# Two-layer encoder: expert weights laid out by the host in units freed one by one, four-expert rounds at both ends, input projection chunk by chunk, layers written out, second norm's factor behind the router

### Which function is being tuned?

```python
h = rms_norm(x, attn_norm[l])
mq, mkv, mkr, sq, sk, sv, dq, dk, dv = split(h @ w_in[l])      # w_in: 1024 x 2080
x = x + concat(mla(...), swa(...), diff(...)) @ w_out[l]       # w_out: 1024 x 1024
t = rms_norm(x, ffn_norm[l])
g_logits = t @ w_rg + b_rg                                     # 4 groups, top 1
e_logits = t @ w_re + b_re                                     # 8 experts a group, top 2 inside the group
for e in range(32):                                            # F = 256
    x = x + ((silu(t @ w_gate[e]) * (t @ w_up[e]) * comb[:, e:e+1]) @ w_down[e])
```

### Which lines change?

The host lays the experts' weights out as ring units: units 0 to 3 of a round hold two of the eight k-chunks of gate and up of all four experts, units 4 and 5 hold one half of the output columns of the down weights of all four. Each unit is one transfer of 2.10 MB, waited for by itself and freed by itself. `QUAD` reorders the rounds, so that the wide ones are rounds 1, 3 and 5. Gate and up go chunk by chunk over all four experts; the down product goes half by half; in the last round the scatter of the first half stands ahead of the second half's product. From round 1 on, `prepare` for the next round stands ahead of gate and up, with a second `hTg` buffer. The input projection runs chunk by chunk over six products in five waited parts. x itself is turned for the router and picked; the factor `rs` is applied to the logits, to Silu's argument (`slot_rs`) and, through `wts`, to the combining weight. The loop over the layers is written out. `const` is loaded behind the second part of `w_in`, and the final gain behind `w_out`.

```diff
+QUAD = (2, 0, 3, 1, 4, 7, 5, 6)
...
-    if i in WIDE:
-        return (2 * i, 2, PAIR_SLOTS) if i < 2 else (4 + NE, 2, PAIR_SLOTS)
-    return 4 + 4 * i, 4, ONE_SLOTS
+    e = QUAD[i]
+    if wide(i):
+        return (2 * e, 2, PAIR_SLOTS) if e < 2 else (4 + NE, 2, PAIR_SLOTS)
+    return 4 + 4 * e, 4, ONE_SLOTS
 def wide(i):
-    return i in WIDE
+    return QUAD[i] in WIDE
+
+
+def gu_bank(i, which):
+    return 6 + (which if wide(i) else i % 2)
...
+IN_PARTS = ((0, 1), (1, 2), (2, 4), (4, 6), (6, 8))
...
+def expert_units(w_gate, w_up, w_down):
+
+    quads = list(QUAD)
+    out = np.empty((L, NIT, 6, P, UNIT), np.float32)
+    g, u = (w.reshape(L, NIT, 4, 4, 2, P, F)[:, quads] for w in (w_gate, w_up))
+    d = w_down.reshape(L, NIT, 4, 2, P, 2, 512)[:, quads]
+    for n, e in enumerate(ORDER):
+        for v, w in ((0, g), (1, u)):
+            out[:, :, 0:4].reshape(L, NIT, 4, P, 2, 4, 2, F)[:, :, :, :, :, n, v] = w[:, :, e].transpose(0, 1, 2, 4, 3, 5)
+        out[:, :, 4:6].reshape(L, NIT, 2, P, 4, 2, 512)[:, :, :, :, n] = d[:, :, e].transpose(0, 1, 4, 3, 2, 5)
+    return out.reshape(L * NIT, 6, P, UNIT)
...
-            sp.dma_start(x[:, :, :], x_d).then_inc(s["x_landed"], 16)
+            for tt in range(TT):
+                sp.dma_start(x[:, tt, :], x_d[:, tt, :]).then_inc(s["x_landed"], 16)
+
+            def unit_load(l, n):
+
+                sp.dma_start(ring[:, BUF[n] * UNIT:(BUF[n] + 1) * UNIT], w_units[l * NIT + n // 6, n % 6]).then_inc(landed[BUF[n]], 16)
             def pass_loads(l, before, first):
                 for n in range(NUNIT):
-                    i, j = n // 6, n % 6
-                    held = [m for m in range(n) if BUF[m] == BUF[n]]
-                    if held:
-                        sp.wait_ge(s["freed"], FREED * before + FREED + freed_by(held[-1]) + 1)
-                    elif first:
+                    held = held_by(n)
+                    if held is None and first:
                         sp.wait_ge(s["freed_attn"], 4 * l + (1, 1, 1, 1, 1, 2, 3, 3, 4)[BUF[n]])
                     else:
-                        sp.wait_ge(s["freed"], FREED * before + freed_by(last_unit(BUF[n])) + 1)
-                    if j < 4:
-                        e = l * NE + 4 * i + ORDER[j]
-                        sp.dma_start(unit_gu(n)[:, 0, :], dyn(gate_d, e)).then_inc(landed[BUF[n]], 16)
-                        sp.dma_start(unit_gu(n)[:, 1, :], dyn(up_d, e)).then_inc(landed[BUF[n]], 16)
-                    else:
-                        for c in range(2):
-                            e = l * NE + 4 * i + ORDER[2 * (j - 4) + c]
-                            sp.dma_start(unit_down(n, c), dyn(down_d, e)).then_inc(landed[BUF[n]], 16)
-
-            with sp.Fori(0, L) as l:
+                        sp.wait_ge(s["freed"], FREED * before + (last_unit(BUF[n]) + 1 if held is None else FREED + held + 1))
+                        past(sp)
+                    unit_load(l, n)
+
+            for l in range(L):
                 before = sp.snap(passes)
...
+                for n, (k0, k1) in enumerate(IN_PARTS):
+                    for b in range(k0 * IN_W // UNIT if n == 0 else (k0 * IN_W - 1) // UNIT + 1, (k1 * IN_W - 1) // UNIT + 1):
                         unit_empty(b)
-                    src = win_d[bass.ds(l, 1), :, k, :].rearrange("a p n -> (a p) n")
-                    sp.dma_start(win[:, k, :], src).then_inc(s["landed_in_lo" if k < 4 else "landed_in_hi"], 16)
-                sp.dma_start(wq, dyn(wuq_d, l)).then_inc(s["landed_uq"], 16)
-                sp.dma_start(wkv, dyn(wukv_d, l)).then_inc(s["landed_ukv"], 16)
+                    sp.dma_start(ring[:, k0 * IN_W:k1 * IN_W], w_in[l, :, k0 * IN_W:k1 * IN_W]).then_inc(landed_in[n], 16)
+                    if l == 0 and n == 1:
+                        sp.dma_start(cst[:, N_HEAD:N_CONST], const[:, N_HEAD:N_CONST]).then_inc(s["const_landed"], 16)
+                sp.dma_start(wup, w_up[l]).then_inc(s["landed_up"], 16)
                 for b in (6, 7):
                     unit_empty(b)
-                past(sp)
-                for m in range(4):
-                    sp.dma_start(wout[:, m, :, :], wout_part(l, m)).then_inc(s["landed_wo"], 16)
+                    sp.dma_start(ring[:, b * UNIT:(b + 1) * UNIT], w_out[l, :, (b - 6) * UNIT:(b - 5) * UNIT]).then_inc(s["landed_wo"], 16)
+                if l == 0:
+                    with nc.allow_non_contiguous_dma("one row for every partition"):
+                        sp.dma_start(g_fin[:, :], final_norm.rearrange("(a n) -> a n", a=1).broadcast_to([P, D])).then_inc(s["fin_landed"], 16)
                 pass_loads(l, before, True)
...
                 for k in range(KD):
+                    if k % 4 == 0 and which == 0 and l == 0:
+                        pe.wait_ge(s["x_landed"], 32)
+                    elif k % 4 == 0 and which == 0:
+                        pe.wait_ge(s["x_act" if tt == 0 else "x_dve"], 2 * l - 1 + k // 4)
+                    elif k % 4 == 0:
+                        pe.wait_ge(s["x_mixed"], 4 * l + 2 * tt + k // 4 + 1)
+                    t = pe.transpose(ps[:, 2 * tt + k // 4, (k % 4) * P:(k % 4 + 1) * P], x[:, tt, k * P:(k + 1) * P], ident)
                     if k % 4 == 3:
                         t.then_inc(s["hT_ps"], 1)
+            def prepare(q, i):
                 pe.wait_ge(s["pick_ready"], q + 1)
                 for tt in range(TT):
+                    mm = pe.matmul(ps[:, 4, 256:261], pick[:, tt, :], comb[:, tt, QUAD[i], :],
                                    start=(tt == 0), stop=(tt == TT - 1))
                 mm.then_inc(s["comb_ps"], 1)
                 for bank, k0 in ((5, 0), (4, 4)):
+                    if bank == 4:
+                        pe.wait_ge(s["comb_sb"], q + 1)
                     for k in range(k0, k0 + 4):
                         for tt in range(TT):
+                            mm = pe.matmul(ps[:, bank, (k - k0) * P:(k - k0 + 1) * P], x[:, tt, k * P:(k + 1) * P], pick[:, tt, :],
                                            start=(tt == 0), stop=(tt == TT - 1))
                     mm.then_inc(s["gath_ps"], 1)
+            for l in range(L):
...
-                pe.wait_ge(s["landed_in_lo"], 64 * l + 64)
-                for j in range(6):
-                    if j < 2:
-                        pe.wait_ge(s["hT_sb"], 8 * l + 2 * j + 2)
-                    project_in(j, 0, KD // 2)
-                pe.wait_ge(s["landed_in_hi"], 64 * l + 64)
-                for j in range(6):
-                    project_in(j, KD // 2, KD)
+                for n, (k0, k1) in enumerate(IN_PARTS):
+                    pe.wait_ge(landed_in[n], 16 * l + 16)
+                    for k in range(k0, k1):
+                        for j, turned_out in ((4, 1), (0, 1), (5, 3), (2, 3), (1, 3), (3, 4)) if k < KD - 1 else ((0, 4), (1, 4), (2, 4), (3, 4), (4, 4), (5, 4)):
+                            if k == 0:
+                                pe.wait_ge(s["hT_sb"], 8 * l + turned_out)
+                            project_in(j, k, k + 1)
...
                     def gate_up(i):
+                        for k in range(KD):
+                            n = 6 * i + k // 2
+                            if k % 2 == 0:
+                                unit_in(n)
+                            for j in range(4):
+                                r0, w = (64 * (j % 2), 64) if wide(i) else (32 * ORDER[j], 32)
+                                mm = pe.matmul(ps[r0:r0 + w, gu_bank(i, j // 2), :].rearrange("p (w f) -> p w f", w=2),
+                                               hTg[i % 2][:, k, r0:r0 + w], unit_gu(n)[:, k % 2, j],
+                                               start=(k == 0), stop=(k == KD - 1))
+                                if wide(i) and k == KD - 1 and j == 1:
+                                    mm.then_inc(s["gu_ps"], 1)
+                            if k in (1, 3, 5):
+                                mm.then_inc(s["freed"], 1)
+                        mm.then_inc(s["gu_ps"], 1)
                     def project_down(i, half, which):
                         for c in range(2):
                             for j in range(2) if wide(i) else range(4):
                                 r0, w = (64 * j, 64) if wide(i) else (32 * ORDER[j], 32)
                                 mm = pe.matmul(ps[r0:r0 + w, 4 + half, :], hidT[which][:, c, r0:r0 + w],
+                                               unit_down(6 * i + 4 + half)[:, 2 * which + j, c, :],
                                                start=(which == 0 and c == 0), stop=(c == 1 and which == int(wide(i))),
                                                skip_group_check=True)
                         if which == int(wide(i)):
                             mm.then_inc(s["y_ps"], 1)
+
+                    def scatter(u, half):
+
+                        pe.wait_ge(s["y_dve" if half == 0 else "y_act"], u + 1)
+                        for tt in range(TT):
```

(120 more changed lines are left out.)

199 lines of the change are left out of this document (76 added, 123 removed).

### Where does the old version spend its time?

One profiled execution on the slowest core, in us unless ns is written; L12 is line 12 of the kernel. 1 busy time (PEld: TensorE's weight loads), 2 busy tenths in 40 slices (PEclk: granted clock), 3 DMA queues, 4 the chain that ended last, 5 costly groups with the idle time before them and its releaser, 6 DMA issues.

```text
span 846.2 us, 10286 instructions
## 1 busy us (share of the span) xinstructions
PE 715.5 (85%) x3636; PEld 382.3 (45%) x3636; DVE 215.6 (25%) x678; ACT 136.4 (16%) x379; POOL 39.3 (5%) x85
## 2 busy tenths in 40 slices
PE   2999879988999956858979998889799997855995
PEld 1555556545444413423455655555643443313441
DVE  2021575242111101101121327652510111101113
ACT  1011355011000000000011124621110000000001
POOL 2031000000000000000011200000000000000001
PEclk8899989898999988879999998979799999878898
DMA  9900660242999999999990019011749999999981
GB/s 364 415 32 2 246 251 1 99 187 112 401 413 419 416 415 421 415 415 419 419 396 10 0 70 421 9 55 46 297 186 418 414 415 420 415 415 420 416 355 51
DMA packets 42718, 234.68 MB, mean 277 GB/s; under 512 B 3616, under 2 KB 3744, under 8 KB 24096
## 3 DMA queue, kind: packets, MB, share of 16 engines
q1 hardware_dynamic: 42224, 232.21, 67.4%
q10 hardware_dynamic: 432, 1.70, 0.5%
HBM read 232.85 MB, written 1.05 MB: 276 GB/s over the span
## 4 chain that ended last, share of the span: by engine, by line
PE 66%; DMA 20%; DVE 6%; ACT 3%; issue 3%; DVEq 1%; POOLq 1%; SPq 1%; ACTq 0%
DMA ring<-in_w_up_dram 18%; PE banks L763 18%; PE banks L557 14%; PE banks L780 6%; PE banks L542 6%; PE banks L637 6%; PE banks L826 3%; PE banks L662 3%; DMA ring<-in_w_in_dram 2%; PE banks L693 2%; PE banks L589 1%; PE banks L596 1%; PE banks L534 1%; PE banks L700 1%; PE banks L673 1%
## 5 line engine op out<-in xcount | busy, mean ns | idle before, releaser
L763 PE MATMUL banks<-ring,shared 128*32 128x512 f32 (+1 forms) x1024 | 167.7, 645 | 56.3 <-DMA ring<-in_w_up_dram 56.3
L557 PE MATMUL banks<-ring 128*128 128x384 f32 (+2 forms) x320 | 115.9, 524 | 12.2 <-DMA ring<-in_w_in_dram 10.8
L763 PEld LDWEIGHTS banks<-ring,shared 128*32 128x32 f32 (+1 forms) x1024 | 48.9, 128 | 163.8 <-issue 122.9
L557 PEld LDWEIGHTS banks<-ring 128*128 128x128 f32 x320 | 61.9, 195 | 63.3 <-issue 42.5
L780 PE MATMUL banks<-ring,shared 128*32 128x512 f32 (+1 forms) x512 | 78.9, 595 | 7.7 <-DVE shared L1319 7.7
L542 PE MATMUL banks<-shared,hA 128*128 128x128 f32 x576 | 73.9, 290 | 0.0
L542 PEld LDWEIGHTS banks<-shared,hA 128*128 128x128 f32 x576 | 71.0, 205 | 0.0
L1354 DVE SCALAR_TENSOR_TENSOR shared<-shared,cc,banks 128x256 f32<-128x256 f32 x22 | 10.6, 481 | 219.6 <-ACT shared L952 219.6
L637 PE MATMUL banks<-ring 128*128 128x512 f32 x128 | 61.3, 622 | 0.0
L826 PE MATMUL banks<-shared 128*128 128x512 f32 x128 | 59.2, 605 | 0.0
L780 PEld LDWEIGHTS banks<-ring,shared 128*32 128x32 f32 (+1 forms) x512 | 22.6, 120 | 53.5 <-issue 41.9
(11 more groups left out here) (188 smaller groups left out, 603.6 us busy)
## 6 DMA issues: line engine op xcount, KB each, us to landing
ring<-in_w_gate_dram SPq DMA_DIRECT2D x64, 1024.0 KB, 15.7
ring<-in_w_up_dram SPq DMA_DIRECT2D x64, 1024.0 KB, 17.2
ring<-in_w_down_dram SPq DMA_DIRECT2D x64, 1024.0 KB, 17.5
ring<-in_w_in_dram SPq DMA_DIRECT2D x16, 1040.0 KB, 16.0
ring<-in_w_out_dram SPq DMA_DIRECT2D x8, 1024.0 KB, 16.8
ring<-in_mla_w_uq_dram SPq DMA_DIRECT2D x2, 864.0 KB, 18.8
ring<-in_mla_w_ukv_dram SPq DMA_DIRECT2D x2, 768.0 KB, 19.8
cst<-const_dram ACTq DMA_DIRECT2D x1, 1078.5 KB, 9.8
```

Of the source, the lines that this page charges most:

```text
L557: mm = pe.matmul(ps[:, bank, 0:w], hT[:, k, tt * P:(tt + 1) * P], win[:, k, c0:c0 + w], start=(k == 0), stop=(k == KD - 1))
L763: mm = pe.matmul(ps[r0:r0 + w, bank, :].rearrange("p (w f) -> p w f", w=2), hTg[:, k, r0:r0 + w], unit_gu(6 * i + j)[:, :, k * F:(k + 1) * F],
```

### What were the times without the change?

| | |
|---|---|
| time, median of 3 runs | 843.87 us (839.89 to 849.2) |
| the profiled execution's own time | 848.03 us |
| its span, 10286 instructions | 846.2 us |
| TensorE matmuls busy | 715.5 us (85%) |
| VectorE, ScalarE, GpSimd busy | 215.6, 136.4, 39.3 us |
| bytes moved | 234.68 MB, mean 277 GB/s |
| chain that ended last, by engine | TensorE 66%, DMA 20%, VectorE 6%, ScalarE 3% |

### What was expected?

The prediction took the kernel as bound by the weight stream in the expert stage and by TensorE elsewhere. Its terms summed to -55 us, giving a forecast of 789 us, range 774 to 812.

### Did it help?

New time over old: 0.9433, so faster.

The changed kernel takes 798.17 us (median of 4 runs, 796.84 to 799.23) against 846.54 us for the kernel before (4 runs, 839.89 to 851.23). The ratio is 0.9433 with a 95% interval of 0.9361 to 0.9505, 48.4 us less. The two profiled spans are 846.2 and 796.8 us; the 49.4 us between them are what the traces can divide.

What follows compares the result with a forecast made beforehand.

Steps and rivals of the forecast that it cites:

- the norm's factor: From the residual add to the router, 15.6 us would fall to about 8.6 with x turned directly: -7 a layer, -14.
- Start of the first projection: First input projection, waiting until 20.38 us for half of its weights, could start at about 10: -10 us.
- Products that end together delay the low-rank norms: Input projection: all six products end together, so the low-rank norms start later, +3 us a layer: +6.
- Restart of the stream: Expert stage: first ring unit comes free after a quarter of a 7 us gate-up: -6.5 us a layer, -13.
- The tail: Last gate-up unit's landing to next projection: 33.3 us would become 18, thus -15; end of layer 2 shorter by about 9.
- The rate: Weight stream in the expert stage: taken as 417 GB/s, so 39 units take 196 us; no gain was counted.
- The slower case: Single-unit waits lower TensorE's clock, projections and most expert rounds take up to twice their time: about 870 us; slower by over 1%: 0.03.

### Why was the prediction right, and where a step missed?

The prediction was 789 us, range 774 to 812, by a sum of -55 us from 843.87; the kernel took 798.17, 48.4 less than the 846.54 measured beside it, and the spans differ by -49.4. The view of the kernel as bound by the weight stream held. One term of the sum, the norm's factor, failed, and a gain outside the sum hid most of that: the nearness of the number is in part luck.

**The main cause.** The kernel is faster because the expert stages, which are bound by the weight stream, lost 44.6 of the 49.4 us: the stream restarts sooner (-12.1), moves the same bytes faster (-9.2) and is followed by less work (-23.3). Taken back one at a time in the changed kernel, freeing the gate-up units only when a round's four are done cost 21.2 us, the wide rounds at the ends 22.9, waiting for a round's units together 10.1, rows of 4 and 8 KB in place of 16 KB 10.6. These overlap (their sum is 64.8, more than the 44.6), and the late freeing went beyond the kernel before, with a restart after 12.3 us where that one had 8.8, and let TensorE's clock fall in layer 2's last round. The parts need each other: the same order of rounds that is worth 22.9 us in the changed kernel brought 2.8 us alone in the kernel before (843.52 against 846.30, with an interval from 0.3 to 7).

**Start of the first projection** (predicted -10, by beginning at the first eighth of the weights): it starts at 9.17 us in place of 20.38, -11.2. This was read from the traces, no run isolates it.

**Products that end together delay the low-rank norms** (predicted +6): +4.4, 1.9 us in layer 1 and 2.5 in layer 2. In layer 1 GpSimd's factors and ScalarE's scaling stand in the chain from 41.3 to 46.1 us, where the kernel before went from product to turn without a gap.

**The norm's factor behind the router** (predicted -14): this step failed. The prediction read much of the 15.6 us from the residual add at 169.45 to the router's product at 185.02 as waits on square, factor and scaled copy, and expected 8.6 to be left; the same stretch took 14.1 us in the changed kernel (161.52 to 175.66). From the add on to the first gate-up product nothing was gained: 33.3 and 34.3 us in the two layers before, 33.9 in both after. The longer stretch from the low-rank turn to the first gate-up product grew by 2.0 us, 1.8 of them ahead of the add. For the first half of x there was hardly a wait. The timeline of the kernel before:

```profile
167.53 7.03 PE L637 MATMUL banks<-ring 128*128 128x512 f32 x16
...
172.44 2.15 ACT L845 ACTIVATE hA<-x,rs 128x1024 f32<-128x1024 f32 x1 [1.12 <-POOL rs L975]
...
174.64 1.09 PE L526 MATMUL banks<-cst,hA 128*128 128x128 f32 x8
```

TensorE is at the output projection until 174.56, and the turn starts at 174.64: the chain names ScalarE's copy, which ended 0.05 us before the turn, but 0.1 us was all to be had. For the second half the wait was real, 7.1 us from the add's end to the use of the logits. But the factor did not leave the path, it only joined it later: the selection needs the finished factor. In the changed kernel TensorE first does the other half's router product and the seeding of the accumulators (2.6 us), and VectorE squares only behind the take-out, so that 6.9 us remain. With these two orders put right the kernel took 792.44 us, 5.7 less, with 5.35 us there. Behind the logits the change added work: from the use of the logits to the first picking product the kernel before takes 7.3 us in layer 1 (187.03 to 194.33) and 8.1 in layer 2, the changed one 8.5 in both (178.57 to 187.05), with more small VectorE instructions in between.

**Restart of the stream** (predicted -13, since a quarter of a 7 us gate-up frees the first buffer in place of half of one of 13.88): -12.1. The prediction's own figures give 6.9 less 1.8, so 5.2 us a layer and -10.4, and not the -6.5 a layer that it put down; that the sum came so near is luck. That time hangs on the restart was shown by freeing the gate-up units of a round together: a restart 9.5 us later made layer 1's expert stage 8.3 us longer. The whole kernel took 21.2 us more, of which a part belongs to the clock, at 0.50 in layer 2's last round.

**The tail** (predicted -15 in layer 1 and -9 in layer 2): -15.7 and -7.6. Single waits and narrow rounds both carry it: waiting for a round's units together made the kernel 10.1 us slower, and with wide rounds at the ends layer 2's tail was about 5.5 us longer. Two parts of layer 1's were counted without being named, since the measured 33.3 us held them and the new 18 did not: the 2.86 us at the loop's end, and 1.7 us that the lower clock added to the last half of the gate-up (8.78 us against 7.09 in layer 2).

**The rate** (not in the prediction, which kept 417 GB/s): 427, worth 9.2 us over 39 units in each of the two layers, and 417 again with rows of 4 and 8 KB, with which the kernel took 808.80 us, near the upper end of the range. So a gain that was overlooked made up for more than half of one that did not come.

**The slower case** (TensorE's clock falls at single waits, 870 us): it did not come. TensorE's mean granted clock rose, from 0.923 to 0.962, and in most of layer 1's expert stage from 0.91 to 1.00; it was 1.00 in the last rounds of both layers. It is no empty fear: in the traced run with rows of 4 and 8 KB the clock was 0.50 in the last round, and the tail grew by more than 2 us a layer.

### What carries over to other kernels?

In a stage bound by a stream through a ring, the time is its restart, its bytes over its rate, and what stands behind the last unit; order the units so that the first is freed and the last used with the least work, and put the smallest rounds at both ends. Narrow rounds at both ends pay only when their work is cut along the same line as the units: they were worth 22.9 us with such units and 2.8 without. At the start they matter as much as at the end, since two wide rounds in a row left holes in the stream, 210 GB/s over 5 us at the lowest.

Before a wait is counted as a gain, look at what the waiting engine did meanwhile: a chain of waits names the last of two near-equal releasers. An operation moved behind its consumer is saved only if nothing soon after needs it, and if the engines' own order lets the work that is now free go first.

### What did the runs show of the hardware, unexpected?

- The rate of one core's load stream depends on row length well above the small sizes: 427 GB/s with rows of 16 KB, 417 with rows of 8 and 4 KB at the same transfer size. The Trainium skill (DMA: Bandwidth & Descriptors, section "Why small descriptors are slow (HBM only)") puts the loss on a fixed cost per packet and per operation, and holds merging to be worth it only at 256 B and less; the direction agrees with these traces, but the 2.4% between the rates came with 10.6 us here, at rows far longer than that. The section "Where 436 GB/s comes from" of the same page of the Trainium skill has loads from HBM bound at about 358 GB/s a core, as the half of what a stack gives to two; here one core runs, and its 427 GB/s over 160 us stand above that share, so the measurement decides.
- TensorE's clock falls in the last, stream-paced round in some kernels and not in others that differ little: 1.00 in the changed kernel, 0.70 over 10 us when TensorE waits for a round's gate-up units together, 0.50 in the traced run with rows of 4 and 8 KB. By the Trainium skill (TensorE: Matmul & The Clock Gate, section "Loop structure matters more than you think") products split up by long DMA waits run cold. The trace with the shorter rows agrees, with 1.77 us busy of 4 ahead of the fall; the changed kernel's last round does not, with 1.56 busy of 4 and a clock of 1.00. What decides between them is not shown. Where the clock fell, the slower stream cost a second time, in the tail: that run took 812.94 us, and four others of the same kernel about 808.7.
